# A bidirectional encoder layer: the first four chunks of the backward pass ordered by weight, and later requests for rows and constants

## The chip, the cores and the metric

The kernel runs on all 8 cores of one Trainium2 chip, one batch element per core, with no traffic between the cores. The metric is the device time in microseconds (us) of the slowest core, median of several runs. Profiles are of one execution, and the views below are of its slowest core, core 5.

## What is computed

One layer on x of 8 x 4096 x 1024, float32. It has a mixing half and a gated-convolution half:

```python
h = rmsnorm(x, g_pre_mix)
q, k, v, g, u, sv, a_ret, a_sgu = split(h @ w_in)        # widths 512 512 1024 1024 1024 1024 1024 1024
y_ret = (layernorm(retention_fwd(q, k, v) + retention_bwd(q, k, v)) * silu(g)) @ w_ret_o
y_sgu = (gelu(u) * spatial(layernorm(gelu(sv)))) @ w_sgu_o # 128 positions per chunk, 4 groups
x = x + rmsnorm((sigmoid(a_ret) * y_ret + sigmoid(a_sgu) * y_sgu) @ w_out, g_post_mix)
x = x + rmsnorm(conv_gated_mlp(rmsnorm(x, g_pre_ffn)), g_post_ffn)
```

The retention has 4 heads (key width 128, value width 256) and is recurrent over 32 chunks of 128 positions, once in each direction: a state per head is decayed, and the chunk's k^T v is added to it. Rotary embedding is applied to q and k.

## The kernel before

The program has three stages. The **backward pass** goes over the 32 chunks from the last to the first (round r treats chunk 31 - r). The **forward pass** then goes over 8 blocks of 512 positions and does the rest of the mixing half. The last stage is the convolution half. Only the backward pass is touched by the change; it ends with the products that start the forward pass.

In a round of the backward pass, an x tile of 128 x 1024 is loaded by SyncE (`load_x`), ScalarE takes its sum of squares (`square`), GpSimd the inverse root (`rstd`), ScalarE scales it (`normed`), TensorE transposes it (`htrans`, 8 transposes into one PSUM bank) and VectorE writes it to SBUF with the norm's gain (`ht`). From it TensorE makes the keys (8 matmuls with `wk_`) and the values (2 x 8 matmuls with `wv_`, one PSUM bank for each half of 512 columns). VectorE multiplies the keys with cosine and sine (4 instructions), GpSimd adds them up and scales them by the decay (`kc`, `kz`), and ScalarE copies the values (`v8`). One round later `kv_mm` forms k^T v for the four heads, VectorE updates the state R32, and ScalarE copies that to bf16. Two rounds later (LAG = 2) `sv` makes the SGU projection of the chunk, 2 x 8 matmuls with the blocks SV0 and SV1 in `wbuf`; ScalarE applies gelu (`gating`), VectorE takes the statistics and writes the normalised z. SyncE stores k, v, the state, z, and every fourth round the transposed h (1 MB), to DRAM for the forward pass.

Each engine's program is written out by hand and is in order; the engines meet on semaphores. PSUM banks are given out by `place(...)`, in one turn over all 8 banks, and the order of those calls has to be that of TensorE's program.

There are two DMA queues. SyncE's carries everything in its program's order: x tiles, tables, stores. GpSimd's carries the weights, since these are converted from float32 to bf16 on their way. At the start GpSimd issues the key weights (1 MB as bf16), the value weights as two row halves (1 MB each), and the blocks SV0 and SV1 (1 MB each), all at once. Ten of the further 15 blocks are requested one by one in the rounds of CAST_R, the first three into `wbuf` and the others into a DRAM scratch (`wblk`); the last five follow at the start of the forward pass. SyncE issues at the start six x tiles, the norm gains, the logits, the cosine and sine tables of two blocks, the decay constants (`dcs`), and with the broadcast row `gposth`, the spatial bias `bspb` and the spatial weights `wspf` three loads that are needed later in the pass. The tables `DT`, `XIF` and `XIB` are made from `dcs` in rounds 6 to 14; `wspT` and `CT` from the spatial weights in rounds 1 to 6.

TensorE's program in the first rounds reads: two transposes; then per round the transposes of round r + 2, the keys (L785 and around), the values, the state product of round r - 1, and from round 2 on the SV products of round r - 2. Round 0 waits for the key weights, and after its keys for both value halves.

## Time and profile before

| | |
|---|---|
| time, median of 3 runs | 2276.05 us |
| lowest of the runs | 2273.83 us |
| the profiled execution | 2272.4 us from its first to its last instruction on the slowest core; the cores lie between 2253.9 and 2272.4 us |
| TensorE busy | 2191.2 us, 96% |
| VectorE, ScalarE, GpSimd busy | 59%, 43%, 41% |
| chain that ended last | TensorE 85%, DMA 6%, VectorE 4% |
| DMA | 360.77 MB, mean 159 GB/s |

The profiled execution is measured from the first to the last instruction of the slowest core; the runs' times hold the start and the end of the program too. PE is TensorE, PEld its weight loads, DVE VectorE, ACT ScalarE, POOL GpSimd, SP SyncE. A busy share is an average over the three stages. The DMA share is what the packets' durations come to over 16 engines' time; packets overlap, so it can pass 1. A megabyte in the DMA view counts the bytes written.

### The profile page before, as it was taken

To read this page: it belongs to the slowest core of one execution; us is meant where nothing else is said; L and a number is where in the kernel's file an instruction comes from. 1 tells how busy PE (TensorE), PEld (TensorE's weight loads), DVE (VectorE), ACT (ScalarE), POOL (GpSimd) and SP (SyncE) were. 2 spreads that over 40 slices of the span, in tenths; PEclk is the share of its full clock that TensorE was granted. 3 is DMA by queue.
4 is the path that set the end of the run, shared out by engine and by line. 5 is a ranking of instruction groups with operands and counts; after the bars stand their busy time and mean duration, and the time that the engine had idled before them with its cause. 6 is when DMAs were issued, how large, how long until landed. Compare 5 with 4: busy or idle time off the path is not lost.

```text
span 2272.4 us, 41088 instructions; the slowest of 8 cores (2253.9 to 2272.4 us)
## 1 busy us (share of the span) xinstructions
PE 2191.2 (96%) x14069; PEld 1319.1 (58%) x14069; DVE 1342.1 (59%) x2219; ACT 985.1 (43%) x1689; POOL 938.2 (41%) x1641
## 2 busy tenths in 40 slices
PE   2999999999999999999999979999999999999998
PEld 1544444545454545454545467777777777777774
DVE  1675667465555555565646467666666666666662
ACT  2795553323242424141414346544545445554442
POOL 2444445243434343434343334444444444444443
PEclk8999999999999999999999999999999999999999
DMA  9999997989998989888665950011111111111112
GB/s 190 226 208 219 239 178 173 212 299 205 293 219 271 216 265 222 267 218 266 205 232 165 341 205 29 29 57 57 56 57 57 56 57 57 57 57 38 39 37 76
DMA packets 112584, 360.77 MB, mean 159 GB/s; under 512 B 9856, under 2 KB 43776, under 8 KB 91776
## 3 DMA queue, kind: packets, MB, share of 16 engines
q1 hardware_dynamic: 78144, 319.83, 44.1%
q0 software_dynamic: 34240, 38.31, 13.4%
q8 instruction: 121, 1.98, 0.4%
q14 instruction: 79, 0.65, 0.1%
HBM read 325.89 MB, written 100.40 MB: 188 GB/s over the span
## 4 chain that ended last, share of the span: by engine, by line
PE 85%; DMA 6%; DVE 4%; issue 2%; POOL 2%; ACT 1%; SPq 0%; DVEq 0%; POOLq 0%; ACTq 0%
PE pb L696 29%; PE pb L745 24%; PE pb L689 14%; PE pb L763 13%; DMA z_scr<-kT 3%; DMA T<-w_in 2%; DMA xb<-x_scr 1%; PE pb L703 1%; DVE acc L1378 1%; PE pb L710 1%; DVE st L1312 1%; PE pb L728 1%; DVE R L1206 0%; PE pb L869 0%; DVE yr L1335 0%
## 5 line engine op out<-in xcount | busy, mean ns | idle before, releaser
L1378 DVE SCALAR_TENSOR_TENSOR acc<-pb,cw,acc 128x512 f32<-128x512 f32 x704 | 525.2, 750 | 325.2 <-ACT acc L1117 286.9
L745 PE MATMUL pb<-HB,WUP 128*128 128x258 bf16 x5632 | 673.5, 273 | 15.2 <-DVE acc L1378 14.4
L745 PEld LDWEIGHTS pb<-HB,WUP 128*128 128x128 bf16 x5632 | 546.6, 97 | 157.8 <-issue 23.0
L696 PE MATMUL pb<-hT,wbuf 128*128 128x512 bf16 x2304 | 529.5, 379 | 0.0
L1581 POOL TENSOR_TENSOR actT<-acc 128x128 bf16<-128x128 f32 x704 | 298.7, 456 | 496.7 <-DVE acc L1378 480.1
L1117 ACT ACTIVATE acc<-pb,cb,cw 128x512 f32<-128x512 f32 x352 | 274.0, 779 | 408.8 <-PE pb L745 408.8
L763 PE MATMUL pb<-WDN,actT 128*128 128x512 bf16 x1408 | 354.3, 379 | 0.0
L696 PEld LDWEIGHTS pb<-hT,wbuf 128*128 128x128 bf16 x2304 | 218.9, 98 | 232.9 <-issue 1.0
L763 PEld LDWEIGHTS pb<-WDN,actT 128*128 128x128 bf16 x1408 | 136.5, 98 | 100.5
L1548 POOL TENSOR_TENSOR sg<-tmp 128x512 bf16<-128x512 f32 x64 | 80.9, 1264 | 210.3 <-DVE tmp L1346 210.3
L1206 DVE SCALAR_TENSOR_TENSOR R<-R,dc,pb 128x256 f32<-128x256 f32 x240 | 100.5, 476 | 50.2 <-PE pb L710 49.8
L1029 ACT ACTIVATE kT<-pb 128x512 bf16<-128x512 bf16 x32 | 19.1, 598 | 236.6 <-PE pb L703 236.6
L696 PE MATMUL pb<-yr,wbuf 128*128 128x512 bf16 x512 | 121.0, 379 | 0.0
L696 PE MATMUL pb<-T,wbuf 128*128 128x512 bf16 x512 | 120.9, 379 | 0.0
L689 PE MATMUL pb<-wbuf,sg 128*128 128x512 bf16 x512 | 113.5, 383 | 2.0 <-POOL sg L1548 2.0
L689 PE MATMUL pb<-T,yr 128*128 128x512 bf16 x384 | 91.0, 395 | 24.8 <-DMA T<-w_in 21.1
L1121 ACT ACTIVATE acc<-acc 128x512 f32<-128x512 f32 x176 | 109.4, 621 | 11.2 <-DVE acc L1378 11.2
L1527 POOL TENSOR_SCALAR smr<-mv 128x4 f32<-128x4 f32 x32 | 6.1, 191 | 241.0 <-DVE mv L1318 241.0
L1344 DVE SCALAR_TENSOR_TENSOR tmp<-T,pb 128x512 f32<-128x512 bf16 x64 | 44.0, 688 | 90.5 <-PE pb L696 85.9
L689 PE MATMUL pb<-T,hT 128*128 128x512 bf16 x384 | 87.0, 384 | 4.6 <-DVE tmp L1234 4.6
L689 PEld LDWEIGHTS pb<-wbuf,sg 128*128 128x128 bf16 x512 | 50.5, 99 | 63.5 <-issue 4.3
L696 PEld LDWEIGHTS pb<-yr,wbuf 128*128 128x128 bf16 x512 | 50.1, 98 | 60.4
(153 smaller groups left out, 2623.8 us busy)
## 6 DMA issues: line engine op xcount, KB each, us to landing
wbuf<-wblk SPq DMA_DIRECT2D x117, 1024.0 KB, 9.9
xb<-x_scr SPq DMA_DIRECT2D x62, 512.0 KB, 4.1
out<-xb SPq DMA_DIRECT2D x32, 512.0 KB, 2.7
sg<-x SPq DMA_DIRECT2D x22, 512.0 KB, 13.0
wup_b<-w_up POOLq DMA_DIRECT2D x11, 1024.0 KB, 24.3
WUP<-wup_b SPq DMA_DIRECT2D x11, 1024.0 KB, 14.2
xr<-x SPq DMA_DIRECT2D x16, 512.0 KB, 8.4
yr<-x SPq DMA_DIRECT2D x16, 512.0 KB, 13.1
```

Source lines behind the costliest of these rows:

```text
L689: ins = e.matmul(bank(*key), lhsT=lhs[:, kb, c * 128:(c + 1) * 128], rhs=w[:, kb, :], start=(kb == 0), stop=(kb == 7))
L696: ins = e.matmul(bank(*key), lhsT=w[:, kb, (b % 4) * 128:(b % 4) * 128 + 128], rhs=rhs[:, kb, :], start=(kb == 0), stop=(kb == 7))
L703: ins = e.transpose(bankt(*key)[:, kb * 128:(kb + 1) * 128], src[:, kb * 128:(kb + 1) * 128], identb[:])
L745: ins = e.matmul(up_pair(K)[:, t * 512:t * 512 + 258], lhsT=WUP[ch // 4][:, kb, (ch % 4) * 128:(ch % 4) * 128 + 128], rhs=HB[j % 2][:, kb, ...
L763: ins = e.matmul(banks[4 + 2 * (P % 2) + n], lhsT=actT[:, q, :], rhs=WDN[:, jj, n * 512:(n + 1) * 512], start=(jj == 0), stop=(jj == NJ - 1))
L1117: act(out=acc[2 * (p % 2) + half][:], in_=up_pair(K)[:].rearrange("p (t n) -> p t n", t=2)[:, :, 0:256], func=AF.Identity, bias=cb[:, ch:c ...
L1121: act(out=a[:], in_=a[:], func=AF.Gelu_apprx_tanh)._wait_ge(f_cv, 2 * K).then_inc(f_ga, 1)
L1206: stt(out=R32[:, h, :], in0=R32[:, h, :], scalar=dc[:, d0 + h:d0 + h + 1], in1=src, op0=ALU.mult, op1=ALU.add).then_inc(v_R, 1)
L1344: stt(out=tmp[2 * (b % 2)][:], in0=ts_[:, b, :], scalar=1.0, in1=bank('SO', j, b), op0=ALU.add, op1=ALU.mult)._wait_ge(p_so, n + 1).then_i ...
L1378: stt(out=a[:], in0=u[:, :, tap:tap + 256], scalar=cw[:, ch, tap:tap + 1], in1=a[:], op0=ALU.mult, op1=ALU.add).then_inc(f_cv, 1)
L1548: tt(out=mT[:, b, :], in0=tmp[2 * (b % 2)][:], in1=tmp[2 * (b % 2) + 1][:], op=ALU.add)._wait_ge(v_m2, n + 1).then_inc(g_m, 1)
L1581: ins = tt(out=actT[:, slot[j, i, c4][0], :], in0=acc[2 * (p % 2)][:, c4 // 2, r], in1=acc[2 * (p % 2) + 1][:, c4 // 2, r], op=ALU.mult)
```

## The change

- TensorE does the first four chunks weight by weight: keys of chunks 0 to 3, then the first value half of the four, then the second, with the transposes of later chunks between; then the state products of the first three. From round 4 on the rounds are as before. The SV products of the first five chunks are moved: one in round 4, two in round 5, two in round 6; from round 7 on each comes two rounds after its chunk, as before. The other engines' programs and the order of the PSUM banks follow.
- The value weights come as two column halves (all 1024 rows, 512 columns each) with a semaphore each. The key and value waits follow the new order.
- SyncE issues four x tiles and the first table, then waits for the key weights, issues one x tile, waits for the first value half, issues the sixth tile and the second table, waits for the second value half, and issues two more tiles. The decay constants are requested in round 1, `gposth`, `bspb` and `wspf` in round 4; what is made from the latter is done in rounds 6 to 10.
- CAST_R: each further weight block is requested two rounds later (the last one round later).
- The semaphore of `gpostffn` is shared with that of the three rows.

The core of the diff; the rest carries the same order to the remaining waits:

```diff
@@ -30,7 +30,7 @@
 UPG = [0, 2, 3, 4, 5, 0, 1, 2, 3, 4, 5]
 DNP = [0, 5, 11, 16, 22]
 FFN_CAST_AT = [4, 14]
-CAST_R = [2, 5, 8, 11, 14, 17, 20, 23, 26, 29]
+CAST_R = [4, 7, 10, 13, 16, 19, 22, 25, 28, 30]
 NSV = 2
 LAG = 2
 SPAT_AT = [2, 3, 6, 7, 8, 11, 12, 13]
...
@@ -352,25 +352,45 @@
             def kv_val(m, hp):
                 return 4 * m + 2 * hp + 2
 
-            for r in range(2):
+            def v_val(r, n):
+                return 4 * n + r + 1 if r < 4 else 2 * r + n + 1
+
+            def sv_of(r):
+                if r < 7:
+                    return {4: (0,), 5: (1, 2), 6: (3, 4)}.get(r, ())
+                return (r - LAG,) if r < NCHUNK + LAG else ()
+
+            for r in range(3):
                 place(('H', r), ALL, v_hT, r + 1)
-            for r in range(NCHUNK):
+            place(('K', 0), ALL, v_rm, 1)
+            place(('H', 3), ALL, v_hT, 4)
+            for r in range(1, 4):
+                place(('K', r), ALL, v_rm, r + 1)
+            for n in range(2):
+                for r in range(4):
+                    place(('V', r, n), ALL, a_v, v_val(r, n))
+                place(('H', 4 + n), ALL, v_hT, 5 + n)
+            for m in range(3):
+                for hp in range(2):
+                    place(('B', m, hp), ALL, v_R, kv_val(m, hp))
+            for r in range(4, NCHUNK):
                 if r + 2 < NCHUNK:
                     place(('H', r + 2), ALL, v_hT, r + 3)
                 place(('K', r), ALL, v_rm, r + 1)
                 for n in range(2):
-                    place(('V', r, n), ALL, a_v, 2 * r + n + 1)
-                if r > 0:
-                    for hp in range(2):
-                        place(('B', r - 1, hp), ALL, v_R, kv_val(r - 1, hp))
-                if r == 2:
+                    place(('V', r, n), ALL, a_v, v_val(r, n))
...
@@ -476,19 +496,29 @@
                 e.dma_start(out=lgt, in_=logits[0:1, :].to_broadcast([128, 8])).then_inc(d_const, 16)
                 e.dma_start(out=cv[:], in_=cvec[:, :]).then_inc(d_const, 16)
                 load_x(1)
+                load_x(2)
                 load_cs(0)
-                for q in range(2, NX):
-                    load_x(q)
-                e.dma_start(out=dcs, in_=dconst[:, :, :]).then_inc(d_dc, 16)
+                load_x(3)
+                e.wait_ge(d_kv[0], 16)
+                load_x(4)
+                e.wait_ge(d_kv[1], 16)
+                load_x(5)
                 load_cs(1)
-                e.dma_start(out=gposth[:], in_=rows[0:1, :].to_broadcast([128, D])).then_inc(d_c2w, 16)
-                e.dma_start(out=bspb, in_=bsprow.to_broadcast([128, 512]).rearrange("p (g n) -> p g n", g=4)).then_inc(d_c2w, 16)
-                e.dma_start(out=wspf, in_=wsp.rearrange("g p q -> p g q")).then_inc(d_c2w, 16)
+                e.wait_ge(d_kv[2], 16)
+                load_x(6)
+                load_x(7)
                 for r in range(NCHUNK):
                     i = NCHUNK - 1 - r
                     s, c = divmod(i, CPS)
                     u = r // CPS
-                    if r + NX < NCHUNK:
+                    if r == 1:
+                        e.dma_start(out=dcs, in_=dconst[:, :, :]).then_inc(d_dc, 16)
+                    if r == 4:
+                        e.dma_start(out=gposth[:], in_=rows[0:1, :].to_broadcast([128, D])).then_inc(d_c2w, 16)
+                        e.dma_start(out=bspb, in_=bsprow.to_broadcast([128, 512]).rearrange("p (g n) -> p g n", g=4)).then_inc(
+                            d_c2w, 16)
+                        e.dma_start(out=wspf, in_=wsp.rearrange("g p q -> p g q")).then_inc(d_c2w, 16)
+                    if r >= 2 and r + NX < NCHUNK:
                         load_x(r + NX)
...
@@ -498,12 +528,12 @@
                     if s > 0:
                         e.wait_ge(g_rot, 2 * r + 2)
                         e.dma_start(out=k_scr[s][:, c * 512:(c + 1) * 512], in_=kc[:, c, :]).then_inc(d_kst[c], 16)
-                        e.wait_ge(a_v, 2 * r + 2)
+                        e.wait_ge(a_v, v_val(r, 1))
                         e.dma_start(out=v_scr[s][:, c * D:(c + 1) * D], in_=v8[:, c, :]).then_inc(d_vst[c], 16)
                     if r >= 2:
                         store_rb(r - 2)
-                    if r >= LAG + 2:
-                        store_z(r - LAG - 2)
+                    for m in sv_of(r - 2):
+                        store_z(m)
...
+                def key_mm(r):
+                    s, c = divmod(NCHUNK - 1 - r, CPS)
+                    e.wait_ge(v_hT, r + 1)
+                    tokmm(p_k, ('K', r), hTb[s % 2], c, wk_)
+
+                def value_mm(r, n):
+                    s, c = divmod(NCHUNK - 1 - r, CPS)
+                    tokmm(p_v, ('V', r, n), hTb[s % 2], c, wv_[:, :, n * 512:(n + 1) * 512])
+
+                def back_mm(m):
+                    e.wait_ge(g_kz, m + 1)
+                    e.wait_ge(a_v, v_val(m, 1))
+                    for hp in range(2):
+                        kv_mm(('B', m, hp), (NCHUNK - 1 - m) % CPS, hp)
+
                 e.wait_ge(d_ident, 16)
                 htrans(0)
                 htrans(1)
-                for r in range(NCHUNK):
-                    i = NCHUNK - 1 - r
-                    s, c = divmod(i, CPS)
+                htrans(2)
+                e.wait_ge(d_kv[0], 16)
+                key_mm(0)
+                htrans(3)
+                for r in range(1, 4):
+                    key_mm(r)
+                for n in range(2):
+                    e.wait_ge(d_kv[1 + n], 16)
+                    for r in range(4):
+                        value_mm(r, n)
+                    htrans(4 + n)
+                for m in range(3):
+                    back_mm(m)
+                for r in range(4, NCHUNK):
                     if r + 2 < NCHUNK:
                         htrans(r + 2)
-                    e.wait_ge(v_hT, r + 1)
-                    if r == 0:
-                        e.wait_ge(d_kv[0], 16)
-                    tokmm(p_k, ('K', r), hTb[s % 2], c, wk_)
-                    if r == 0:
-                        e.wait_ge(d_kv[1], 32)
+                    key_mm(r)
                     for n in range(2):
-                        tokmm(p_v, ('V', r, n), hTb[s % 2], c, wv_[:, :, n * 512:(n + 1) * 512])
-                    if r > 0:
-                        e.wait_ge(g_kz, r)
-                        e.wait_ge(a_v, 2 * r)
-                        for hp in range(2):
-                            kv_mm(('B', r - 1, hp), (i + 1) % CPS, hp)
-                    if r == 2:
+                        value_mm(r, n)
+                    back_mm(r - 1)
+                    if r == 7:
                         e.wait_ge(s_vset, 3)
                         trans(s_pset, ('W',), wspb.rearrange("p g q -> p (g q)"), 4)
-                    if r == 5:
+                    if r == 9:
                         e.wait_ge(s_vset, 4)
                         free(e, 'W1')
                         e.matmul(bank('W1'), lhsT=ones[:], rhs=wspT[:].rearrange("p g q -> p (g q)"), start=True,
                                  stop=True).then_inc(s_pset, 1)
-                    if r >= LAG:
-                        sv(r - LAG)
+                    for m in sv_of(r):
+                        sv(m)
...
+                def value(r, n):
+                    c = (NCHUNK - 1 - r) % CPS
+                    if r >= CPS and n == 0:
+                        e.wait_ge(p_kv, 2 * (r - 3))
+                        e.wait_ge(d_vst[c], 16 * (r // CPS))
+                    act(out=v8[:, c, n * 512:(n + 1) * 512], in_=bank('V', r, n),
+                        func=AF.Identity)._wait_ge(p_v, v_val(r, n)).then_inc(a_v, 1)
+
+                for n in range(2):
+                    square(4 + n)
+                    normed(4 + n)
+                    for r in range(4):
+                        value(r, n)
+                for m in range(3):
+                    rbf_copy(m, rst[m])
+                square(6)
+                normed(6)
+                square(7)
+                for r in range(4, NCHUNK):
                     if 6 <= r < 14:
                         if r == 6:
                             e.wait_ge(d_dc, 16)
@@ -1005,18 +1069,13 @@
                     if r + 4 < NCHUNK:
                         square(r + 4)
                     for n in range(2):
-                        if r >= CPS and n == 0:
-                            e.wait_ge(p_kv, 2 * (r - 3))
-                            e.wait_ge(d_vst[c], 16 * (r // CPS))
-                        act(out=v8[:, c, n * 512:(n + 1) * 512], in_=bank('V', r, n),
-                            func=AF.Identity)._wait_ge(p_v, 2 * r + n + 1).then_inc(a_v, 1)
-                    if r > 0:
-                        m = r - 1
-                        if m >= 4:
-                            e.wait_ge(d_rbst[m % 4], 16 * (m // 4))
-                        rbf_copy(m, rst[m % 4])
-                    if r >= LAG:
-                        gating(r - LAG)
+                        value(r, n)
+                    m = r - 1
+                    if m >= 4:
+                        e.wait_ge(d_rbst[m % 4], 16 * (m // 4))
+                    rbf_copy(m, rst[m % 4])
+                    for m in sv_of(r):
+                        gating(m)
...
+                e.wait_ge(d_const, 16 * 3)
+                for r in range(4):
+                    ht(r)
+                e.wait_ge(s_aset, 1)
+                e.tensor_scalar_add(out=lg[:], in0=lg[:], scalar1=1.0).then_inc(s_vset, 1)
+                e.tensor_scalar_mul(out=lg[:], in0=lg[:], scalar1=-1.0)._wait_ge(s_aset, 2).then_inc(s_vset, 1)
+                for r in range(4):
+                    key_rot(r)
+                ht(4)
+                ht(5)
+                e.wait_ge(s_aset, 3)
+                for m in range(3):
+                    r_update(m, 'B', m, 4)
+                for r in range(4, NCHUNK):
+                    if r == 6:
+                        z_write(0)
+                    if r + 2 < NCHUNK:
+                        ht(r + 2)
+                    for m in sv_of(r - 2):
+                        if m > 0:
+                            z_write(m)
+                    key_rot(r)
...
@@ -1421,8 +1489,8 @@
                 e.dma_start(out=identb[:], in_=ident[:, :]).then_inc(d_ident, 16)
                 e.dma_start(out=wk_, in_=w_in[:, 512:1024].rearrange("(kb p) c -> p kb c", p=128)).then_inc(d_kv[0], 16)
                 for n in range(2):
-                    e.dma_start(out=wv_[:, 4 * n:4 * n + 4, :], in_=w_in[n * 512:(n + 1) * 512, 1024:2048].rearrange(
-                        "(kb p) c -> p kb c", p=128)).then_inc(d_kv[1], 16)
+                    e.dma_start(out=wv_[:, :, n * 512:(n + 1) * 512], in_=w_in[:, 1024 + n * 512:1536 + n * 512].rearrange(
+                        "(kb p) c -> p kb c", p=128)).then_inc(d_kv[1 + n], 16)
                 for k in range(NSV):
                     to_wbuf(k)
                 e.memset(mhalf[:], -0.5).then_inc(s_g, 1)
...
+                for r in range(4):
+                    key_sum(r)
+                for q in range(4, 8):
+                    rstd(q)
+                for r in range(4, NCHUNK):
+                    if r + 4 < NCHUNK:
+                        rstd(r + 4)
+                    key_sum(r)
                     if r in CAST_R:
                         b = NSV + CAST_R.index(r)
                         if b < NW:
                             to_wbuf(b)
                         else:
                             to_scratch(b)
-                    if r >= LAG + 1:
-                        z_root(r - LAG - 1)
+                    for m in sv_of(r - 1):
+                        z_root(m)
```

## Rows read from the trace of the kernel before

**Rows 1.** The page, its first line.
```profile
span 2272.4 us, 41088 instructions; the slowest of 8 cores (2253.9 to 2272.4 us)
```

**Rows 2.** Chain of waits, first 120 us: start us, us, what.
```profile
4.02 43.13 DMA T<-w_in
...
47.29 5.73 PE pb L689 x16
...
53.47 5.18 PE pb L689 x24
58.65 0.44 PE pb L710 x4
59.09 0.45 PE pb L703 x8
...
65.37 3.45 PE pb L689 x16
```

**Rows 3.** Timeline, first 70 us, TensorE: start, us, what, [idle before <-releaser].
```profile
23.84 3.57 PE L689 MATMUL pb<-T,yr 128*128 128x512 bf16 x8 [1.26 <-DMA T<-w_in]
...
47.29 5.73 PE L689 MATMUL pb<-T,yr 128*128 128x512 bf16 x16 [19.88 <-DMA T<-w_in]
...
65.21 3.62 PE L689 MATMUL pb<-wbuf,yr 128*128 128x512 bf16 x16
```

**Rows 4.** Weight requests in the timeline, then tiles T, wbuf (0:60), wbuf (92:120).
```profile
2.36 0.92 POOL L1422 DMA_DIRECT2D T<-w_in  x1
...
3.28 1.50 POOL L1424 DMA_DIRECT2D T<-w_in  x2
...
L1399 POOL DMA_DIRECT2D wbuf<-w_in x2: 903/903/903, 4.8 to 5.6; - x2
...
DMA to landing us min/median/max: 21.3/34.7/43.1
...
DMA to landing us min/median/max: 50.7/55.4/60.1
...
DMA to landing us min/median/max: 20.1/20.1/20.1
```

**Rows 5.** DMA queues: 0 to 47.2; 47.2 to 65.7; 66.4 to 84.7 with its cast.
```profile
q1 hardware_dynamic: 2793, 5.73, 41.3%
...
q0 software_dynamic: 1705, 1.71, 71.9%
q1 hardware_dynamic: 789, 2.07, 35.5%
...
q1 hardware_dynamic: 1249, 2.85, 61.3%
q0 software_dynamic: 1040, 1.05, 43.9%
...
wbuf<-w_in POOLq DMA_DIRECT2D x1, 1024.0 KB, 18.2
```

**Rows 6.** Stretches: busy us of PE, PEld, DVE, ACT, POOL; clock; DMA share, GB/s.
```profile
90.00:100.00 10.00, 10.00 (x56) 4.95 (x54) 6.60 (x15) 5.86 (x11) 4.84 (x8) 1.00 0.52 107
120.00:130.00 10.00, 10.00 (x56) 5.00 (x55) 8.08 (x19) 9.19 (x15) 4.87 (x8) 1.00 0.69 175
220.00:230.00 10.00, 6.35 (x29) 2.77 (x28) 6.20 (x13) 3.16 (x5) 3.19 (x5) 0.83 1.15 216
...
270.00:280.00 10.00, 9.64 (x40) 4.30 (x41) 8.76 (x20) 6.90 (x12) 7.19 (x11) 0.83 1.01 321
160.00:320.00 160.00, 151.74 (x814) 74.92 (x813) 98.28 (x205) 90.76 (x149) 68.37 (x117) 0.98 1.08 219
320.00:365.00 45.00, 45.00 (x227) 21.46 (x225) 29.12 (x61) 17.42 (x29) 15.03 (x25) 1.00 0.52 135
```

**Rows 7.** Waits, 100 to 370 us: total, times, longest.
```profile
DVE kT L1177 <- DMA z_scr<-kT: 45.5, 11, 9.3
...
PE pb L689 <- DVE tmp L1234: 8.3, 4, 3.7
```

More of the change, by code:

```diff
@@ L361, in build_nc @@
                 for n in range(2):
-                    place(('V', r, n), ALL, a_v, 2 * r + n + 1)
-                if r > 0:
-                    for hp in range(2):
-                        place(('B', r - 1, hp), ALL, v_R, kv_val(r - 1, hp))
-                if r == 2:
+                    place(('V', r, n), ALL, a_v, v_val(r, n))
+                for hp in range(2):
+                    place(('B', r - 1, hp), ALL, v_R, kv_val(r - 1, hp))
+                if r == 7:
                     place(('W',), ALL, s_vset, 4)
-                if r == 5:
+                if r == 9:
                     place(('W1',), ALL, s_vset, 5)
-                for m in range(r - LAG, r - LAG + 1 if r < NCHUNK - 1 else NCHUNK):
+                for m in sv_of(r):
                     for n in range(2):
-                        if m >= 0:
-                            place(('SV', m, n), ALL, a_gs, 2 * m + n + 1)
+                        place(('SV', m, n), ALL, a_gs, 2 * m + n + 1)
+            for m in range(NCHUNK - LAG, NCHUNK):
+                for n in range(2):
+                    place(('SV', m, n), ALL, a_gs, 2 * m + n + 1)
             for j in range(NST + 1):
@@ L665, in sync_prog @@
                 load_up(4)
-                e.dma_start(out=gpostffn[:], in_=rows[1:2, :].to_broadcast([128, D])).then_inc(d_gp, 16)
+                e.dma_start(out=gpostffn[:], in_=rows[1:2, :].to_broadcast([128, D])).then_inc(d_c2w, 16)
                 e.wait_ge(p_wo, 8 * NST)
@@ L765, in down @@
                     ins.then_inc(f_dn, 1)
+                def key_mm(r):
[8 more added lines that the diff above has]
+                    e.wait_ge(a_v, v_val(m, 1))
+                    for hp in range(2):
+                        kv_mm(('B', m, hp), (NCHUNK - 1 - m) % CPS, hp)
                 e.wait_ge(d_ident, 16)
@@ L976, in scalar_prog @@
                         normed(q - 1)
+                normed(3)
                 e.wait_ge(d_const, 16 * 3)
@@ L994, in decay @@
                             s_z, 2 * h + 2).then_inc(s_aset, 1)
-                for r in range(NCHUNK):
-                    i = NCHUNK - 1 - r
-                    c = i % CPS
+                def value(r, n):
[5 more added lines that the diff above has]
+                        func=AF.Identity)._wait_ge(p_v, v_val(r, n)).then_inc(a_v, 1)
+                for n in range(2):
+                    square(4 + n)
[8 more added lines that the diff above has]
+                for r in range(4, NCHUNK):
                     if 6 <= r < 14:
@@ L1207, in r_update, with key_rot @@
                                 op1=ALU.add).then_inc(v_R, 1)
-                e.wait_ge(d_const, 16 * 3)
-                ht(0)
-                ht(1)
-                e.wait_ge(s_aset, 1)
-                e.tensor_scalar_add(out=lg[:], in0=lg[:], scalar1=1.0).then_inc(s_vset, 1)
-                e.tensor_scalar_mul(out=lg[:], in0=lg[:], scalar1=-1.0)._wait_ge(s_aset, 2).then_inc(s_vset, 1)
-                for r in range(NCHUNK):
-                    i = NCHUNK - 1 - r
-                    s, c = divmod(i, CPS)
+                def key_rot(r):
+                    c = (NCHUNK - 1 - r) % CPS
                     u = r // CPS
-                    if r + 2 < NCHUNK:
-                        ht(r + 2)
-                    if r >= LAG + 2:
-                        z_write(r - LAG - 2)
                     if c == CPS - 1:
@@ L1452, in gpsimd_prog, with key_sum @@
                     rstd(q)
-                for r in range(NCHUNK):
-                    i = NCHUNK - 1 - r
-                    c = i % CPS
-                    if r + 4 < NCHUNK:
-                        rstd(r + 4)
+                def key_sum(r):
+                    c = (NCHUNK - 1 - r) % CPS
                     q4 = rt[r % 2]
@@ L1476, in gpsimd_prog @@
                             to_scratch(b)
-                    if r >= LAG + 1:
-                        z_root(r - LAG - 1)
+                    for m in sv_of(r - 1):
+                        z_root(m)
                 for m in range(NCHUNK - LAG - 1, NCHUNK):
```

23 lines of the change are left out of this document (11 added, 12 removed).

## The prediction

> **What bounds the kernel now.** I began with the page: the span is 2272.4 us [rows 1]. Durations below come from that execution; the median of the runs, 2276.05 us, stands 3.65 us above it, and I carry that distance over.
>
> Next the chain of waits of the first 120 us. Read it for the row in which TensorE stops being the piece named: up to 47.15 us the chain is the transfer of the value weights, from there on TensorE without a gap [rows 2]. The timeline says the same from TensorE's side: one chunk's key product at 23.84 us, then 19.88 us idle until the value weights are there [rows 3]. That idle stretch is what the change can win. The same rows carry a restart price: the first 16 value matmuls took 5.73 us where a warm 16 take 3.45 us [rows 2], 2.3 us lost at the lower of the granted clock's two levels.
>
> A round of the pass, as the chain shows it, is 5.18 us (key and value), 0.45 (transposes), 0.44 (state) and 3.45 (SV products of one chunk) [rows 2], 9.52 us in all.
>
> Third, the DMA view, because a wait that goes is replaced by the next transfer that is late. All weight casts are on POOL's queue in the order key, value, value, SV0, SV1. They were issued at 2.4 to 5.6 us and landed 21.3, 34.7, 43.1, 50.7 and 60.1 us later: at 23.7, 38.0, 47.2, 55.5 and 65.7 [rows 4]. The first SV product began at 65.21 us [rows 3], its second half, which reads SV1, 1.73 us later. So today SV1 is there by about a microsecond, and it is the transfer to watch.
>
> Last, the later pass: between 160 and 320 us the DMA share is 1.08 [rows 6], TensorE waits 8.3 us for key rotations, and these wait behind VectorE's own wait for the z stores [rows 7]. Two of the 10 us windows there show a clock of 0.83, 1.7 us each [rows 6]. That is 11.7 us lost to a DMA-bound stretch.
>
> **The change, part by part.** *Earlier value weights.* Ahead of the second value transfer, SyncE's queue no longer carries the seventh x tile (512 KB), the decay constants (384), the post-norm row (512), the spatial bias (256) and the spatial weights (256), 1920 KB or 1.97 MB. That queue moved 5.73 MB in 41.3% of 47.2 us [rows 5], 3.4 us per MB. So 6.7 us go, and the second half lands near 40.5 us. The form of the halves changes too: 512 columns of all rows instead of all columns of 512 rows. The SV blocks have that form already; the two of them took 13.3 us of engine time for 1.71 MB [rows 5], no more than a value half, so I cost it at nothing, with an upper end of 1.4 us.
>
> *Work put into the wait.* Key products of four chunks and their transposes (3.57 + 3 x 1.73 + 0.9 us) and the first value halves (4 x 1.73) fit before 40.5 us. After it come the second halves (6.9 us), three state updates (1.3), two transposes (0.9), then round 4's key, value and state (5.6) and half an SV product (1.7): TensorE asks for SV1 at about 57 us. VectorE's four rotations and POOL's key sums lie beside this work; rstd(4) now queues behind four key sums on POOL, and ScalarE's first value copies behind normed(4), but 8 PSUM banks cover both.
>
> *The new wait.* SV1 will not be there at 57. Behind the second half there are 13.3 us of cast work left (71.9% of 18.5 us [rows 5]). Before the change SyncE's queue was nearly empty for that: it took 35.5% and moved 2.07 MB, and SV1 landed 18.5 us after the value weights. Now SyncE's program at just that time releases x6 and x7 (1 MB), the constants, key and value stores of four chunks (1.5 MB), h_scr (1 MB), x8, x9, x10, and at r = 4 the three row loads: over 7 MB asked within 20 us. The nearest row for a cast against a full SyncE queue is the one at 66.49 us: landing after 18.2 us with 43.9% of the engines [rows 5]. At that share 13.3 us become 30.3, and SV1 lands at 70.8 us. The lower end is today's 18.5 us, 59.0; the upper end is two casts of 20.1 us in a row [rows 4], 80.7. I take 70.8, since the row has the same queue filling as the new stretch.
>
> The Trainium skill, "DMA: Bandwidth & Descriptors", Queues, rings and completion order, has each engine go round the queues that have work, a packet at a time. By even turns of equal length the 13.3 us would take 26.6, and the sum would be 3.7 us lower; the 66.49 us row has 1040 packets of POOL's queue against 1249 of SyncE's [rows 5], so the turns are not quite even. It speaks against the change in one point: holding requests back protects the weights only while they are held.
>
> *The sum at the front.* When SV1 is read, the new order has done two rounds more of key, value, transposes and state than the old: 2 x 6.07 = 12.1 us. The old program stood there at 66.9 us, the new one at 70.8: 12.1 - 3.9 = 8.2 us ahead. TensorE idles some 14 us before it, so the 2.3 us restart is paid again after SV1; it was paid at 47 us before, but that was inside the 66.9. The front gives **-5.9 us** (ends: -20.0 with SV1 at 59.0 and no restart; +4.0 with SV1 at 80.7).
>
> *Casts two rounds later.* Of the casts after the first two blocks, nine were issued by round 26 and now eight, and all lag by one or two rounds. A cast takes 43.9% of 18.2 us, 8.0 us of all engines [rows 5]. Stretch 160 to 320 us loses 11.7 us because engine time is short there, so this relief is worth between nothing and 8 us; I take **-4**, the middle, as the z wait depends on the queue ahead of a store as much as on the total. The cast moved to the end meets a share of 0.52 [rows 6] and costs nothing; without that cover it would push the forward pass's first blocks by up to its 8 us.
>
> *At nothing:* the three SV products packed into rounds 5 and 6 (same matmuls, the chain is TensorE there); constants and rows requested later (ScalarE wants the decay table in round 6, over 20 us on); the spatial transposes two to five rounds later (0.2 us each, merely moved); gpostffn's other semaphore.
>
> Sum: 2272.4 - 5.9 - 4 = 2262.5 us for the profiled kind of execution, 2266 for the median.
>
> **Rivals.**
> 1. *Forecast*, the value wait is halved and an SV wait takes its place: 2266 (own range 2259 to 2272). 0.45.
> 2. *Even turns*: SV1 at 67.1, front -9.6, and 2262.5. For it: half the packets; against it: casts of 18.2 and 20.1 us under load [rows 4, 5]. 0.10.
> 3. *SV1 in time*: if SyncE's waits on TensorE's results keep its queue thin until 59 us, the front gives -20 and up to -8 follow, 2248 to 2256. For it: 35.5% was all that SyncE's queue took before [rows 5]; against it: x6 to x8 and h_scr wait for almost nothing. 0.15.
> 4. *The DMA-bound stretch takes it back*: TensorE comes to round 12 some 6 us earlier, finds the same bytes and waits 6 us more, and the later casts don't help; 2276. For it: share 1.08; against it: shares of 0.52 and 0.69 between 90 and 130 us, some 8 us of free engine time that the lead can use first [rows 6]. 0.15.
> 5. *Slower*: the burst of four chunks' stores holds SV1 past 76.7 us (66.9 + 12.1 - 2.3 = 76.7, where the work put forward is just eaten), each microsecond beyond costs one; at 80.7 it is +4, 2280. For it: the 20.1 us cast [rows 4]; against it: 59.0 needs no burst at all, and the blocks are partly moved when the burst begins. 0.15.
>
> **How the numbers follow.** The likeliest case gives 2266 us. The range takes in cases 2 and 4, most of 5 and the nearer half of 3: 2252 to 2280. No case reaches 2%, 45.5 us, about what a measurement of this kernel can tell from no change: the whole idle stretch and all losses later come to less than that. Faster by over 2% 0.01, slower by over 2% 0.01, within 0.98.
>
> **What would show it.** The key product at 21 to 24 us; value halves starting near 31 and 40.5; four rounds done by 50. Then the decisive row: TensorE's first product from wbuf followed by a wait of some 10 to 14 us on a transfer wbuf<-w_in, with SV1's time to landing near 65 us (issued at 5.6), and after it a stretch at a lower clock. If that time is near 53, case 3 holds; near 75, case 5. Between 160 and 320 us TensorE's wait for L1234 (8.3 us [rows 7]) should fall to 4 or so; if it stays or grows to 14, case 4. Wrong altogether would be a wait for x tiles in ScalarE's squares of rounds 4 to 6, or a forward pass that waits for a cast.

## The result and the profile after

**2287.2 us against 2276.05: the change made the kernel slower by half a per cent.** The ratio is 1.005, with an interval of 1.0036 to 1.0064; the lowest times are 2285.98 and 2273.83. The forecast was 2266 in a range of 2252 to 2280. Some executions of any kernel on this chip fall into a state that is some per cent slower, and all ratios here leave those out.

The page of after:

```profile
span 2288.4 us, 41092 instructions; the slowest of 8 cores (2271.6 to 2288.4 us)
```

The span to set beside 2272.4 us [rows 1] is 2288.4: 16.0 us more, on core 4. The loss is nearly all in the backward pass. From the forward pass's first product to the end the two kernels take almost the same (means over the eight cores 1908.1 and 1907.0 us); that product starts at 372.0 us in the mean, where it was at 356.9. So the view to read is TensorE's timeline up to there, and in it the gaps (core 4; start us, us, engine, line, what, the idle time before it and its releaser):

```profile
22.26 1.01 PE L733 MATMUL pb<-identb,on 128*128 128x128 bf16 x8 [3.05 <-ACT on L1005]
23.07 3.32 PE L719 MATMUL pb<-T,yr 128*128 128x512 bf16 x8
...
42.98 1.00 PE L733 MATMUL pb<-identb,on 128*128 128x128 bf16 x8 [4.05 <-ACT on L1005]
...
52.44 1.47 PE L740 MATMUL pb<-v,kz 128*128 128x256 bf16 x12
64.21 1.01 PE L733 MATMUL pb<-identb,on 128*128 128x128 bf16 x8 [10.30 <-ACT on L1005]
...
99.23 3.61 PE L719 MATMUL pb<-wbuf,hT 128*128 128x512 bf16 x16 [1.55 <-DVE yr L1217]
...
110.51 0.87 PE L740 MATMUL pb<-v,kz 128*128 128x256 bf16 x4 [2.04 <-ACT gsv L1012]
...
132.91 0.58 PE L740 MATMUL pb<-v,kz 128*128 128x256 bf16 x2 [10.14 <-DVE wspT L1307]
```

The 19.88 us for the value weights [rows 3] are gone. In their place stand waits that the forecast does not have, 4.05, 10.30, 3.6 (in two pieces, 1.55 and 2.04) and 10.14 us, and the wait for SV1, which it does have, is not there. None of them is for a transfer of weights. The weights' own times to landing (tile T, then tile wbuf; issued at 2.4, 3.3, 4.1, 5.0 and 5.9 us):

```profile
DMA to landing us min/median/max: 18.6/26.0/34.2
...
DMA to landing us min/median/max: 43.0/48.4/53.7
```

The key weights are there at 21.0 us, the value halves at 29.3 and 38.3, SV0 at 48.1 and SV1 at 59.6, where it was 65.7 before and forecast at 70.8.

**Whose waits these are.** TensorE's releasers, on the same core. VectorE first: the first three of its rows answer to the wait of 10.30 us, the others to that of 10.14.

```profile
53.79 1.41 DVE L1263 COPY R<-pb 128x256 f32<-128x256 f32 x4
56.03 1.66 DVE L1265 SCALAR_TENSOR_TENSOR R<-R,dc,pb 128x256 f32<-128x256 f32 x4 [0.83 <-ACT Rbf L1017]
58.52 1.65 DVE L1265 SCALAR_TENSOR_TENSOR R<-R,dc,pb 128x256 f32<-128x256 f32 x4 [0.83 <-ACT Rbf L1017]
...
107.59 0.80 DVE L1236 TENSOR_SCALAR kT<-gsv,mv,sms 128x1024 bf16<-128x1024 f32 x1
108.67 0.81 DVE L1236 TENSOR_SCALAR kT<-gsv,mv,sms 128x1024 bf16<-128x1024 f32 x1 [0.27 <-DMA z_scr<-kT]
...
125.29 0.81 DVE L1236 TENSOR_SCALAR kT<-gsv,mv,sms 128x1024 bf16<-128x1024 f32 x1 [6.66 <-DMA z_scr<-kT]
130.29 0.81 DVE L1236 TENSOR_SCALAR kT<-gsv,mv,sms 128x1024 bf16<-128x1024 f32 x1 [4.18 <-DMA z_scr<-kT]
```

Then ScalarE:

```profile
41.41 1.15 ACT L1005 ACTIVATE on<-uT,ss 128x1024 bf16<-128x1024 f32 x1 [10.02 <-POOL ss L1517]
...
54.57 1.29 ACT L1017 ACTIVATE Rbf<-R 128x512 bf16<-128x512 f32 x2 [1.77 <-DVE R L1263]
56.94 0.63 ACT L1017 ACTIVATE Rbf<-R 128x512 bf16<-128x512 f32 x1 [1.08 <-DVE R L1265]
...
60.20 0.63 ACT L1017 ACTIVATE rbc<-R 128x512 bf16<-128x512 f32 x1 [0.15 <-DVE R L1265]
60.74 1.04 ACT L999 ACTIVATE junk<-sg 128x1024 bf16<-128x1024 f32 x1
...
62.82 1.15 ACT L1005 ACTIVATE on<-sg,ss 128x1024 bf16<-128x1024 f32 x1 [0.94 <-POOL ss L1517]
```

And POOL and SyncE's queue:

```profile
30.49 0.73 POOL L1531 TENSOR_TENSOR kc<-tmp 128x256 bf16<-128x256 f32 x1 [8.50 <-ACT zb L1031]
...
39.43 1.04 POOL L1533 TENSOR_TENSOR kz<-kc,zb 128x512 bf16<-128x512 bf16 x1
...
40.82 0.55 POOL L1517 TENSOR_TENSOR ss<-ss,mhalf 128x1 f32<-128x1 f32 x1
...
39.45 0.45 SPq L530 DMA_DIRECT2D k_scr<-kc  x1
48.17 0.33 SPq L532 DMA_DIRECT2D v_scr<-v  x1
...
103.36 0.41 SPq L491 DMA_DIRECT2D z_scr<-kT  x1
...
118.28 0.32 SPq L530 DMA_DIRECT2D k_scr<-kc  x1
...
119.66 0.89 SPq L491 DMA_DIRECT2D z_scr<-kT  x2
```

- **4.05 us at 43.** TensorE's list has chunk 4's transposes between the two column halves. Their input is `normed(4)`, which began at 41.41 after ScalarE had stood 10.02 us for POOL's `rstd(4)`. POOL did that at 40.82, behind the four key sums that the change puts ahead of it (10 us, 30.49 to 40.5). The sums had themselves stood 8.50 us for `zb`, ScalarE's decay column: its input comes from VectorE, where the change puts the writing of all four h tiles ahead of it (28.02 us, against 21.63 in before on core 5).
- **10.30 us at 64.** Chunk 6's transposes need `normed(6)`. The new program puts the three state copies ahead of `square(6)`, and they alternate with VectorE's state updates, each waiting for the other, from 53.79 to 60.8. Then come square, root and norm one after another, 63.97. `x6` had landed at 46.77.
- **10.14 us at 133.** TensorE waits for VectorE, and VectorE waits 6.66 and then 4.18 us for the stores of z(1) and z(2), to write z(3) and z(4) into the same two buffers. SyncE issues both stores at 119.66, since both chunks' SV products are in round 5 and their stores in round 7; they land 5.5 and 10.0 us later. VectorE had written the two by 109.5. So at least half of the delay, 10 to 11 us, is SyncE's program, which stores chunk 7's keys first and stands for them until 118.28. No run issues the z stores ahead of the keys.
- **3.6 us at 99 to 111**: ScalarE and VectorE stand behind the gelu and z of the packed chunks. This is a reading of the timeline; four z buffers leave the 3.6 us as they are (table below).

The clock makes it dearer: in the longer waits and for a while behind them the granted clock is at the lower of its levels, 1.2 GHz. Stretches of the two kernels (busy us of PE, PEld, DVE, ACT and POOL; granted clock; DMA share; GB/s), after on core 4:

```profile
30.00:80.00 50.00, 35.65 (x183) 17.59 (x182) 18.14 (x40) 25.61 (x41) 18.13 (x30) 0.86 1.06 228
80.00:115.00 35.00, 31.19 (x156) 14.51 (x155) 20.42 (x44) 17.00 (x27) 7.61 (x14) 0.95 0.57 157
115.00:150.00 35.00, 24.86 (x125) 11.69 (x124) 18.25 (x37) 22.57 (x35) 12.74 (x22) 0.80 0.74 154
```

and before on core 5:

```profile
30.00:80.00 50.00, 32.71 (x175) 16.11 (x176) 16.40 (x36) 19.16 (x30) 12.55 (x20) 0.80 1.05 195
80.00:115.00 35.00, 34.87 (x188) 17.13 (x187) 24.82 (x58) 24.76 (x40) 15.07 (x27) 1.00 0.88 228
115.00:150.00 35.00, 35.00 (x193) 17.46 (x192) 29.19 (x61) 32.43 (x48) 14.30 (x25) 1.00 0.92 215
```

Where before has TensorE busy without a gap at full clock, from 115 to 150 us, after is busy 24.86 us of 35 at 0.80.

**The balance, in means over the eight cores**, each gap of TensorE of over 0.3 us counted, and "low" the time with the granted clock at 1.2 GHz:

| until the first forward product, us | before | after | a_zring | a_order | a_both | c_hold | b_held |
|---|---|---|---|---|---|---|---|
| idle to 30 us | 21.5 | 19.2 | 19.3 | 18.9 | 19.4 | 19.6 | 22.4 |
| idle 30 to 80 | 17.0 | 14.4 | 14.4 | 11.6 | 10.7 | 4.8 | 17.6 |
| idle 80 to 115 | 0 | 3.6 | 3.6 | 3.8 | 4.0 | 4.8 | 0 |
| idle 115 to 150 | 0 | 10.3 | 4.0 | 10.5 | 4.2 | 2.7 | 0.8 |
| idle from 150 | 5.5 | 6.0 | 1.5 | 5.0 | 1.9 | 1.0 | 7.0 |
| low | 13.7 | 34.5 | 20.1 | 26.4 | 11.9 | 9.8 | 27.7 |
| SV1 lands at | 63.2 | 60.0 | 60.0 | 67.1 | 66.5 | 56.2 | 67.4 |
| first forward product | 356.9 | 372.0 | 358.7 | 366.8 | 353.8 | 346.9 | 364.6 |

After minus before: idle -4.9 up to 80 us, +3.6, +10.3 and +0.5, together +9.5; the rest of the 15.1 us, 5.6, goes with 20.8 us more at the low level.

### The profile page after: what moved, and what is told of

Read it like the earlier page. It is cut to its first block, busy times and chain, and to the rows that moved or that the text cites. A ratio compares the mean times of both kernels' runs of the same rounds, so it can differ in the third digit from the quotient of the medians.

```text
span 2288.4 us, 41092 instructions; the slowest of 8 cores (2271.6 to 2288.4 us)
## 1 busy us (share of the span) xinstructions
PE 2194.6 (96%) x14069; PEld 1319.7 (58%) x14069; DVE 1343.2 (59%) x2219; ACT 982.9 (43%) x1689; POOL 937.9 (41%) x1641
## 4 chain that ended last, share of the span: by engine, by line
PE 83%; DMA 5%; DVE 5%; issue 2%; POOL 2%; ACT 1%; SPq 0%; DVEq 0%; POOLq 0%; ACTq 0%
PE pb L726 29%; PE pb L775 24%; PE pb L719 13%; PE pb L793 13%; DMA z_scr<-kT 3%; DVE acc L1446 1%; DMA xb<-x_scr 1%; PE pb L733 1%; PE pb L740 1%; DMA sg<-x 1%; DVE R L1265 1%; PE pb L758 1%; DVE st L1380 0%; PE pb L916 0%; PE pb L922 0%
## 5 line engine op out<-in xcount | busy, mean ns | idle before, releaser
L1088 ACT ACTIVATE kT<-pb 128x512 bf16<-128x512 bf16 x32 | 19.1, 597 | 236.7 <-PE pb L733 236.7
## 6 DMA issues: line engine op xcount, KB each, us to landing
wbuf<-wblk SPq DMA_DIRECT2D x117, 1024.0 KB, 10.3
WUP<-wup_b SPq DMA_DIRECT2D x11, 1024.0 KB, 13.9
yr<-x SPq DMA_DIRECT2D x16, 512.0 KB, 13.3
```

## Experiments

Each ratio below is to the kernel before, run on the same chip, with its 95% interval. The table above has the traces' sums.

**a_zring: four z buffers instead of two, all else as in after.**

```diff
-            zst = [kT[:, 2 * k:2 * k + 2].rearrange("p c h n -> p (c h n)") for k in range(2)]
+            zst = [kT[:, 2 * k:2 * k + 2].rearrange("p c h n -> p (c h n)") for k in range(2)] + [
+                xr[0][:].bitcast(BF16)[:, 1024 * k:1024 * k + 1024] for k in range(2)]
...
-                    elif m >= 2:
-                        e.wait_ge(d_zst[m % 2], 16 * (m // 2))
+                    elif m >= 4:
+                        e.wait_ge(d_zst[m % 4], 16 * (m // 4))
```

The two new buffers lie in a tile that the forward pass uses, whose first load now waits for their last stores; not shown are semaphores that were merged to free two.

> The changed kernel with four buffers for the normalised z instead of two. Theory A (the changed kernel waits on orders of its own: z stores one round before their buffer is wanted again, and round 4's transposes behind the state copies): TensorE's wait of 10 us near 125 us goes, the z waits after 150 us shrink, the wait of 10 us near 55 us stays; 2270 to 2277 us against 2287. Rival B (the lost time is DMA time: bunched stores and later casts fill the engines, whatever waits for them): another wait takes its place, 2284 to 2287.

Measured: 1.002 (0.9992 to 1.0048); the profiled run took 2276.84 us. TensorE's timeline in its trace, core 0, has in the place of the 10.14 us:

```profile
63.31 1.01 PE L736 MATMUL pb<-identb,on 128*128 128x128 bf16 x8 [10.29 <-ACT on L1008]
...
124.61 0.38 PE L743 MATMUL pb<-v,kz 128*128 128x256 bf16 x2 [2.07 <-DVE wspT L1310]
```

The pass ends 13.3 us earlier in the trace: 6.3 of idle at 115 to 150 us, 4.5 later, 14.4 us less at the low level. So the packed products over two buffers are one cause. The timed gain is smaller than the trace's, 0.3% or some 7 us, the interval overlaps that of after, and this kernel's times spread more than the others'; they fall between the two ranges expected. The firmer timed evidence is a_both against a_order, below.

**a_order: the two orders undone, all else as in after.**

```diff
-                for m in range(3):
-                    rbf_copy(m, rst[m])
                 square(6)
                 normed(6)
+                for m in range(3):
+                    rbf_copy(m, rst[m])
...
                 for r in range(4):
                     key_sum(r)
-                for q in range(4, 8):
+                    if r == 0:
+                        rstd(4)
+                for q in range(5, 8):
```

> The changed kernel with ScalarE's square and normed of x tile 6 ahead of the three state copies, and POOL's rstd of tile 4 after the first key sum instead of the fourth. Theory A: the waits of TensorE of 4 us near 42 us and of 10 us near 55 us fall to 0 and at most 4 (SV1 lands at 59.6 us), 10 us less in front; the wait near 125 us stays; 2275 to 2280 us. Rival B: rounds 4 and on come earlier to the same transfers and wait there; 2284 to 2287.

Measured: 1.004 (1.0024 to 1.0057). The wait for `normed(6)` is gone and another stands at the same place (timeline of TensorE, core 5):

```profile
69.54 3.57 PE L719 MATMUL pb<-wbuf,yr 128*128 128x512 bf16 x8 [11.06 <-DMA wbuf<-w_in]
...
132.27 0.58 PE L740 MATMUL pb<-v,kz 128*128 128x256 bf16 x2 [11.86 <-DVE wspT L1307]
```

That is the wait the prediction named, and SV1 now lands at 69.3 us on this core, the latest of the eight. Of the 4.05 us, 2.56 are left, at 50.53 and for a norm. In time the run is where rival B expected it; its gain on after is inside the intervals. From the second value half (38.9) to SV1, its queues (packets, MB, share of 16 engines) are

```profile
q1 hardware_dynamic: 1960, 5.02, 64.0%
q0 software_dynamic: 1691, 1.70, 43.1%
```

The share of 43.9% taken from [rows 5] seems to be met (43.1%), but neither is a steady share. Once SyncE's queue is full, the rest of the cast hardly moves; 58 to 69.3 us of the same core:

```profile
q1 hardware_dynamic: 957, 2.74, 99.3%
q0 software_dynamic: 67, 0.06, 4.8%
```

Before that, from 38.9 to 58 us, the cast had 65.8%. The stretch behind [rows 5] is mixed in the same way: from 66.4 to 72 us, the cast issued, no packet of it moves beside

```profile
q1 hardware_dynamic: 473, 1.12, 103.4%
```

and from 72 to 82 us 1.00 of its 1.05 MB move at 77.0%. The views do not say why: whether it gets no turn, or only a few of the 16 engines still have packets of it.

What TensorE's stalls have to do with it shows in the first 15.7 us after the second value half, first after (38.3 to 54, core 4), then a_order (38.9 to 54.6, core 5):

```profile
q0 software_dynamic: 1642, 1.66, 80.2%
q1 hardware_dynamic: 572, 1.46, 29.1%
...
q0 software_dynamic: 1428, 1.45, 69.4%
q1 hardware_dynamic: 721, 1.83, 42.2%
```

In after SyncE stands from 39.9 to 48.17 us for chunk 0's values, in a_order until 43.82. So its queue is thinner just then, and the cast is further on when that queue fills. The waits of 11.06 and 10.30 us each stand in the other's shadow, and undoing the order alone gains 5.2 us in the trace.

**a_both: both of them.** The edit is the sum of the two diffs.

> Both of these edits in the changed kernel. Theory A: the gains add up, 2260 to 2268 us, below the kernel before. Rival B: not below 2276, as the DMA engines are full up to 320 us in both kernels.

Measured: 0.9985 (0.9967 to 1.0004). Its trace gains 18.2 us against after, the 13.3 and 5.2 of the single ones added up (18.5). With these two mended the change comes out even: 0.15% with an interval that takes in 1, short of the 2260 to 2268 us expected (median 2271.19). Against a_order it differs by the z buffers alone, 0.9985 to 1.004 on one chip with intervals apart; that is the timed evidence for the buffers.

**b_zring: four z buffers in the kernel before.** The edit is a_zring's.

> The kernel before with four z buffers. Theory A: its z waits between 160 and 320 us (8 us idle and 3 us at the lower clock) go, 2264 to 2270 us. Rival B: the stretch is bound by the DMA engines (share 1.08), so the wait moves to another store or load; 2274 to 2277.

Measured: 0.9975 (0.9962 to 0.9987). Two z buffers already cost the kernel before some 6 us, a little less than expected; idle after 150 us falls from 5.5 to 2.0.

**c_hold: a_both, and SyncE, once the value weights are there, asks for three x tiles, then for nothing until SV1 has landed.** The diff is against a_both.

```diff
                 load_x(6)
                 load_x(7)
+                load_x(8)
+                e.wait_ge(d_wc[1], 16)
                 for r in range(NCHUNK):
...
-                    if r >= 2 and r + NX < NCHUNK:
+                    if r >= 3 and r + NX < NCHUNK:
```

> The changed kernel with four z buffers and the ScalarE and POOL order of the earlier run, and SyncE now also waits for SV1: it loads x tiles 6, 7 and 8, then nothing until SV1 has landed, the stores of chunks 0 to 3, h and the rows after that. Theory A (what is left in front is the wait for SV1, 66 to 69 us, because SyncE's queue shares the engines with it): SV1 lands at 56 to 60 us, TensorE's wait for it falls from 7 to 11 us to 3 or less, 2262 to 2268 us against 2271. Rival B: the stores held back meet rounds 5 to 10 and their waits return there; 2270 to 2274.

Measured: 0.9941 (0.992 to 0.9962), as theory A had it, from two runs. Its queues between the second value half and SV1 (39.1 to 57.9 us, core 6):

```profile
q0 software_dynamic: 1526, 1.53, 60.0%
q1 hardware_dynamic: 486, 1.66, 26.1%
```

SV1 lands at 56.2 us in the mean instead of 66.5, TensorE waits for it on no core, and the idle time from 30 to 80 us is 4.8 us. The pass ends at 346.9 us, 10.0 us sooner than in the kernel before. Rival B's mechanism is there in small: on core 6 TensorE waits 6.45 us at 79.78 us, where ScalarE had stood 11.04 us for an x tile asked for after the hold. What the chunk-by-chunk order would do with the same hold was not run, so the lead belongs to order and hold together; 0.25% of it b_zring has without either. **c_hold_again** is the same kernel once more.

> The mended weight-by-weight kernel (four z buffers, the other ScalarE and POOL order, SyncE waiting for SV1) once more beside the two, unchanged: ratio to the kernel before between 0.992 and 0.997.

Measured: 0.9931 (0.9909 to 0.9954), median 2265.93 us. On this chip the kernel before took 2278.73, so this one beats it by some 13 us by the medians and 16 by the ratio; after, 11 us behind before, it beats by some 24 to 27.

**b_casts: only the ten cast rounds of the change, in the kernel before.**

```diff
-CAST_R = [2, 5, 8, 11, 14, 17, 20, 23, 26, 29]
+CAST_R = [4, 7, 10, 13, 16, 19, 22, 25, 28, 30]
```

> The kernel before with the changed kernel's rounds for the ten later casts, nothing else. The prediction's term: 4 us faster, the z waits between 160 and 320 us fall from some 8 us to 4; 2270 to 2274 us. Rival: the time of the casts doesn't matter for the z waits, 2276 to 2279.

Measured: 0.9988 (0.9966 to 1.0011); the 4 us of the prediction, 0.9982, lie inside this interval, so the times decide nothing and the trace must. Its waits from 60 us on (core 2; us in total, times, longest):

```profile
DVE kT L1177 <- DMA z_scr<-kT: 46.8, 11, 11.2
```

and of TensorE from 20 us on:

```profile
PE pb L689 <- DVE tmp L1234: 8.1, 3, 5.5
```

Against 45.5 and 8.3 us [rows 7], on another core and from 100 us on, that is no relief. The mean end of the pass is 356.9 us in both, and the idle time after 150 us 5.0 against 5.5.

**a_casts: after with casts in rounds 4, 6, 8, 11, 14, 17, 20, 23, 26, 29.**

> The changed kernel with the casts at rounds 4, 6, 8, 11, 14, 17, 20, 23, 26 and 29, the old list but for the first two. If the later casts give the 4 us of the prediction: 2290 to 2293. If they are what makes the changed kernel's middle slower (7 to 12 us of waits after 150 us): 2280 to 2284. If they don't matter: 2286 to 2289.

Measured: 1.0053 (1.0035 to 1.0071), against 1.005 of after, by the times alone and not by a trace: no sign from this side either that the cast rounds matter.

**a_free: after with SyncE's first requests as they were before the change**, the x tiles, decay constants and three rows all at the start and no wait for a weight.

```diff
-                e.wait_ge(d_kv[0], 16)
                 load_x(4)
-                e.wait_ge(d_kv[1], 16)
                 load_x(5)
+                e.dma_start(out=dcs, in_=dconst[:, :, :]).then_inc(d_dc, 16)
...
-                e.wait_ge(d_kv[2], 16)
...
+                e.dma_start(out=gposth[:], in_=rows[0:1, :].to_broadcast([128, D])).then_inc(d_c2w, 16)
...
```

> The changed kernel with SyncE's requests as before the change: no waits for weights, six x tiles, constants and rows at the start. The weights then land as in the kernel before (value halves at 38 and 47 us, SV1 near 66). Theory A (TensorE waits on orders of its own): the waits near 55 and 125 us stay, and 6 to 9 us of later value weights come on top, partly in place of the 4 us wait at 42: 2290 to 2296. Rival: the bunching of held requests costs more than it gives, 2282 to 2286.

Measured: 1.0082 (1.0056 to 1.0109). TensorE's waits from 20 us on (core 3) begin

```profile
PE pb L727 <- ACT on L999: 13.7, 2, 10.3
PE pb L734 <- DVE wspT L1301: 10.8, 1, 10.8
PE pb L713 <- DMA T<-w_in: 10.2, 3, 5.8
```

The value half lands at 49.6 us in the mean instead of 37.5, and the pass ends 4.5 us later; the time is the one theory A expected. Holding the requests is thus worth about 0.3%, with intervals that overlap. The waits for `normed` and for the z buffers stand there unchanged, so they are not of the requests' making.

**b_held: the other way round, before's order of the chunks with the held requests, the late rows and the column halves.**

```diff
+                e.wait_ge(d_kv[0], 16)
+                load_x(4)
+                e.wait_ge(d_kv[1], 16)
+                load_x(5)
...
+                e.wait_ge(d_kv[2], 16)
...
-                if r == 2:
+                if r == 7:
...
-                    e.dma_start(out=wv_[:, 4 * n:4 * n + 4, :], in_=w_in[n * 512:(n + 1) * 512, 1024:2048].rearrange(
+                    e.dma_start(out=wv_[:, :, n * 512:(n + 1) * 512], in_=w_in[:, 1024 + n * 512:1536 + n * 512].rearrange(
```

> One part of the change alone: the chunk-by-chunk order of the kernel before, with the held requests, the later constants and rows and the column halves; casts and SV products as before. Theory A (the request part works and lands the value weights 8 us earlier, the order part costs the new waits): round 0 starts some 16 us after the key weights, the wait for value weights falls from 14 to 20 us to some 8 before the first half and 5 between the halves, SV1 (60 to 66 us) is then waited for by 0 to 8 us; no waits near 55 and 125 us; 2270 to 2275 us. Rival: the held requests come back as waits for x tiles or stores in rounds 1 to 8; 2277 to 2285.

Measured: 1.0015 (1.0003 to 1.0026). TensorE's timeline, core 0:

```profile
37.89 3.57 PE L699 MATMUL pb<-T,yr 128*128 128x512 bf16 x8 [6.23 <-DMA T<-w_in]
...
68.83 3.57 PE L699 MATMUL pb<-wbuf,yr 128*128 128x512 bf16 x8 [12.44 <-DMA wbuf<-w_in]
```

The value half is there 7 us earlier and nothing comes of it: TensorE reaches SV1 earlier and waits 12.44 us, and the low clock level, 22.3 us between 30 and 80 in the mean against 9.4, takes the rest. The time is in the rival's range, but by a longer SV1 wait than theory A's 0 to 8 us and not by x tiles or stores. Between 80 and 150 us, where after idles 13.9 us, it idles 0.8: those waits come with the new order and its packed chunks, not with the held requests. **b_held_z** adds the four z buffers.

> The same with four z buffers. Theory A: 3 to 6 us less than that kernel, as in the kernel before with four buffers; 2266 to 2270 us, short of the weight-by-weight order with its waits mended (ratio 0.994), since TensorE has only two chunks' work to put into the weights' wait. Rival: no gain over that kernel.

Measured: 0.9999 (0.9988 to 1.001), 0.16% below b_held; the gain is the one expected, the 2266 to 2270 us are not reached. Mending the stretch after 150 us only brings this kernel back to even, since SV1 is still waited for.

## Why the prediction was wrong, point by point

- **Value weights earlier: right.** 40.5 us was forecast for the second half, 38.3 measured (means 44.9 and 37.5). Column halves cost nothing that shows, and the four rounds of keys and first halves fitted before it.
- **The wait for SV1: right that it comes, hidden in this kernel, and its size by luck.** TensorE never waited for SV1, since its own stalls of 4.05 and 10.30 us came first. Where they are gone the wait is there, 11.06 us for "some 10 to 14". The Trainium skill, "DMA: Bandwidth & Descriptors", Queues, rings and completion order, has each engine go round the queues that have work. c_hold agrees in direction, 60.0% and 56.2 us with SyncE's queue held. The steady 43.9% behind the forecast of 70.8 us is not there: it is an average over 5.6 us with no packet of the cast, 10 us at 77.0% and a thin end, and "the same queue filling" was never in that row. The share under a full queue was 4.8%, on the last 0.06 MB. The 69.3 us that come near are the latest core; the mean of a_order's eight, 67.1, is rival 2's time for SV1, though by no even turns.
- **The front, -5.9 us: right in sign, the size near by luck.** Idle time up to 80 us fell by 4.9 us, but by other waits than those named, and the low clock level between 30 and 80 us grew from 9.4 to 14.1 us. Where both kernels have the same work behind them, at the transposes that open round 7, after is 2.8 us ahead (102.3 for 105.1, means).
- **"At nothing": the step that failed.** It priced three things at zero by counting matmuls and PSUM banks and didn't walk the other engines' lists. `rstd(4)` behind four key sums (which the prediction saw and trusted to "8 PSUM banks") is 4.05 us; the state copies ahead of `square(6)`, a reordering that the prediction didn't name at all, 10.30 us; and "the three SV products packed into rounds 5 and 6 (same matmuls)" 13.9 us between 80 and 150, with 15.3 us at the low clock level on top, of which four z buffers take 6.3 us of the idle time. The matmuls are the same; what is new is that two rounds in a row send two chunks' z through two buffers, and that the stores are issued together and late. Eight PSUM banks cover a late consumer. They didn't help here, where TensorE waited for its next input.
- **Casts later, -4 us: not seen.** The trace of b_casts shows no relief, and neither its times nor those of a_casts show a gain, though they could hide 4 us. The z wait of that stretch hangs on the number of buffers: four of them take away 3.5 us (before) and 4.5 us (after) where later casts took none.
- **The restart at the lower clock** was counted once. On seven of the eight cores the low level came four times by 150 us: up to the first forward product 34.5 us low against 13.7, with 5.6 us of the time.
- **Rivals.** "Slower" had the sign at 0.15, by SV1 past 76.7 us, and in no core of after or a_order was SV1 that late; "the DMA-bound stretch takes it back" comes nearer in size and is not it either: the large z wait stands at 133 us, a stretch with a DMA share of 0.74, for two stores issued at 119.66 that land 5.5 and 10.0 us later, and from 150 us on the idle time is 6.0 for 5.5.
- **Not settled:** how the 3.6 us at 99 to 111 and the 4.0 us left at 115 to 150 with four z buffers split among the packed chunks' steps, since no run unpacks them; how much of 14.35 us is `rstd(4)` and how much the state copies in time, since a_order undoes both; why the timed gain of a_zring is half of its trace's; and why a cast stands still beside a full SyncE queue.

## What to carry to other kernels

When a change reorders a program, walk the list of every engine that feeds the one you count, not only its own: ask of each moved instruction what now stands ahead of it there, and which buffer's release it delays. Two chunks packed into one round need more buffers behind them, or perhaps, untested here, their stores issued sooner: four z buffers took 6.3 us of waits from the changed kernel (and 0.25% even from the one before, which packs none). And a transfer gained early is worth only as much as the next one on the same queue lets it be: hold everything else until the last of them has landed, if the tiles requested in advance last that long. And a share of the engines read over a whole transfer is no rate to carry elsewhere: cut the stretch where the other queue fills.

## What was unexpected of the hardware

A casting transfer beside a full queue had no steady share, it nearly stood still: in a_order 0.06 MB took the 11.3 us from 58 to 69.3, with SyncE's queue at 99.3%, where the same queue of casts had moved at 65.8% in the 19.1 us before. In after it was 0.11 MB in the 5.6 us from 54 us on, at 12.9% against 96.5%.

So a stalled engine sped up a transfer that it did not use. TensorE's 14 us of other waits delayed SyncE's requests, and SV1 landed 7 us earlier (60.0 against 67.1 in the mean; with the z buffers on both sides, 60.0 in a_zring and 66.5 in a_both). Removing a stall can for that reason gain less than its length. And a lead can be eaten by the clock: b_held idles 3.8 us more than before, and its pass ends 7.7 us later, with twice the time at 1.2 GHz (27.7 us against 13.7).
